# A two-layer hybrid trunk on eight cores: the order of weight loads during the first attention

## The edit

For the first layer, the first piece and `zb` are issued as before. Then the pieces follow one by one as TensorE frees the buffer, `("qkv", 0)` comes behind piece 2, and `zc` behind piece 4. Before, `zb`, `("qkv", 0)` and `zc` were all issued between piece 0 and piece 1. The second layer keeps its order.

```diff
                 if l == 0:
                     load_half(1, 0, None)
-                load(l, "zb")
-                load(l, ("qkv", 0))
-                w.wait_ge(*pe_a.at("kv_end", l))
-                load(l, "zc")
-                if l == 0:
+                    load(l, "zb")
                     for k in range(1, 8):
                         load_half(1, k, (1, k - 1))
+                        if k == 2:
+                            load(l, ("qkv", 0))
+                        if k == 4:
+                            w.wait_ge(*pe_a.at("kv_end", l))
+                            load(l, "zc")
+                else:
+                    load(l, "zb")
+                    load(l, ("qkv", 0))
+                    w.wait_ge(*pe_a.at("kv_end", l))
+                    load(l, "zc")
                 if l:
                     w.wait_ge(*pe_gdn.at("gab", l - 1))
```

## The computation

```
shift, scale, gate = split(silu(c) @ w_mod[l] + b_mod[l])     # w_mod: 1024 x 3072
h    = rms(x) * (1 + scale) + shift
proj = h @ w_in[l]                                            # all mixers' inputs
o_a  = attention(...)        # 8 heads; 256 cached + 1024 own keys
o_b  = gated_deltanet(conv(qkv), ...)
o_c  = chunk_mlp(cu, cv)
br   = [o_a * silu(z_a), o_b * silu(z_b), o_c * silu(z_c)]
y    = sum(sigmoid(gl) * (br @ w_branch[l])) @ w_o[l]
x    = x + gate * y
```

## Baseline

| what | value |
|---|---|
| time, median of three runs | 1588.44 us |
| lowest of them | 1586.79 us |
| profiled execution, its own time | 1590.54 us |
| its span (core 6, the slowest) | 1588.6 us |
| spans of the eight cores | 1578.3 to 1588.6 us |
| busy share: PE, DVE, ACT, POOL | 84%, 54%, 45%, 30% |
| chain that ended last, shares | PE 56%, DVE 16%, DMA 8%, issue 8%, ACT 7%, POOL 5% |
| in that chain, DMA wm<-w_mod | 2% |

### Profiler output for the unedited kernel

One profiled execution on the slowest core, in us unless ns is written; L12 is line 12 of the kernel. 1 busy time (PEld: TensorE's weight loads), 2 busy tenths in 40 slices (PEclk: granted clock), 3 DMA queues, 4 the chain that ended last, 5 costly groups with the idle time before them and its releaser, 6 DMA issues.

```text
span 1588.6 us, 35201 instructions; the slowest of 8 cores (1578.3 to 1588.6 us)
## 1 busy us (share of the span) xinstructions
PE 1329.2 (84%) x13172; PEld 823.8 (52%) x13172; DVE 859.5 (54%) x1517; ACT 715.3 (45%) x1460; POOL 471.1 (30%) x576
## 2 busy tenths in 40 slices
PE   4776699988689978699978769999887999759998
PEld 3444233556478867344444433345636788644443
DVE  1367388144646656335553768934473656552456
ACT  2467596454234443222234779936523544322220
POOL 1134101133466674200001340003336676630000
PEclk9899799989889999799999979999997999879999
DMA  9900843821000000745506007044200000053552
GB/s 185 185 22 12 106 55 44 107 28 14 14 3 16 17 2 15 120 64 70 80 1 118 20 14 89 1 58 66 28 1 15 8 11 16 16 84 63 80 80 106
DMA packets 83029, 80.73 MB, mean 51 GB/s; under 512 B 7856, under 2 KB 75440, under 8 KB 82864
## 3 DMA queue, kind: packets, MB, share of 16 engines
q0 software_dynamic: 62656, 58.04, 27.1%
q1 hardware_dynamic: 20208, 20.45, 4.4%
HBM read 125.76 MB, written 10.75 MB: 86 GB/s over the span
## 4 chain that ended last, share of the span: by engine, by line
PE 56%; DVE 16%; issue 8%; DMA 8%; ACT 7%; POOL 5%; DVEq 0%; SPq 0%; ACTq 0%; POOLq 0%
PE pp L805 8%; PE pp L449 4%; PE pp L800 4%; DVE scr L1339 4%; DVE arena L1159 4%; PE pp L715 4%; PE pp L709 3%; PE pp L578 3%; PE pp L815 3%; DMA wr<-w_in 3%; DMA x<-xin 2%; DMA wm<-w_mod 2%; PE ps L805 2%; PE pp L621 2%; DVE arena L1167 2%
## 5 line engine op out<-in xcount | busy, mean ns | idle before, releaser
L987 ACT ACTIVATE arena<-pp 128x1024 bf16<-128x1024 f32 x160 | 152.6, 1021 | 27.5 <-PE pp L531 27.0
L805 PE MATMUL pp<-hT,wr 128*128 128x512 bf16 x616 | 148.9, 385 | 3.7 <-DMA wr<-w_in 3.7
L1159 DVE TENSOR_TENSOR arena<-pp,arena 128x512 f32<-128x512 f32 (+2 forms) x125 | 81.7, 654 | 125.0 <-ACT arena L1137 120.6
L1644 POOL DMA_DIRECT2D wr<-w_in x32 | 28.3, 886 | 353.6 <-PE pp L800 90.2
L1339 DVE RECIPROCAL scr<-ps 64x512 f32<-64x512 f32 x32 | 107.4, 3355 | 32.4 <-PE ps L551 29.8
L1137 ACT ACTIVATE arena<-pp 128x512 f32<-128x512 f32 x77 | 46.0, 597 | 149.1 <-PE pp L805 149.0
L531 PE MATMUL pp<-arena 100*128 100x512 bf16 x320 | 99.2, 393 | 14.6 <-DVE brT L1159 6.9
L805 PEld LDWEIGHTS pp<-hT,wr 128*128 128x128 bf16 x616 | 60.7, 99 | 79.5 <-issue 8.8
L551 PE MATMUL ps<-arena 128*128 128x512 bf16 x320 | 97.8, 388 | 0.7 <-ACT arena L987 0.7
L1170 DVE TENSOR_REDUCE arena<-scr 128x8 f32<-128x768 f32 (+2 forms) x68 | 50.4, 741 | 71.7 <-ACT scr L1022 66.4
L1159 DVE TENSOR_TENSOR arena<-arena 128x512 f32<-128x512 f32 (+4 forms) x166 | 81.2, 508 | 7.5 <-DVE arena L1159 0.3
(11 more groups left out here) (351 smaller groups left out, 3100.4 us busy)
## 6 DMA issues: line engine op xcount, KB each, us to landing
wr<-w_in POOLq DMA_DIRECT2D x28, 1024.0 KB, 14.0
wm<-w_mod POOLq DMA_DIRECT2D x16, 512.0 KB, 7.1
wr<-w_br POOLq DMA_DIRECT2D x6, 1024.0 KB, 11.3
wr<-w_mod POOLq DMA_DIRECT2D x4, 1024.0 KB, 27.4
x<-xin SPq DMA_DIRECT2D x8, 512.0 KB, 28.7
wr<-w_o POOLq DMA_DIRECT2D x4, 1024.0 KB, 12.2
y<-x SPq DMA_DIRECT2D x8, 512.0 KB, 2.6
nckv<-arena SPq DMA_DIRECT2D x16, 128.0 KB, 1.7
```

The lines of the kernel that those rows point to most:

```text
L805: x = pe.matmul(out=gl[:], lhsT=wgp[:, kc, (oc_ % 4) * 128:(oc_ % 4 + 1) * 128], rhs=hT[:, kc, hf * 512:(hf + 1) * 512], start=(kc == 0), ...
L987: act.activation(out=PT[idx % 3], in_=SP2.tile("S", l, idx)[:], func=AF.Exp, scale=SC).then_inc(*act_attn.up(("PT", l, idx)))
L1159: return dve.tensor_tensor(out=out, in0=in0, in1=in1, op=op)
```

## Measured

The kernel now needs 0.59% less time.

| | before | changed |
|---|---|---|
| time, median | 1590.05 us | 1580.05 us |
| lowest | 1586.79 us | 1576.49 us |
| profiled execution, own time | 1590.54 us | 1576.49 us |
| its span, slowest core | 1588.6 us (core 6) | 1574.6 us (core 1) |

One run of the six of each kernel was a slow one (1657.88 and 1624.69 us) and is left out of the ratio of the times, which is 0.9941, 95% interval 0.9924 to 0.9958: 9.4 us less, between 6.7 and 12.1 us. The forecast time of 1575 us is missed by 5 us; the time lies inside the range.

A forecast was written before the change was run, and what follows sets the result against it. TensorE's 12.29 us wait for the second piece in the first layer's attention was taken to lie on the path to the end. Saving 12.3 us plus about 1 us of restart: 1588.4 - 13.3 = 1575 us, between 1569 and 1583.

The forecast's parts named there:

- The second piece lands in time: First layer's attention: with two loads gone from ahead, the second piece lands near 182.5 us, before TensorE wants it at 184.0.
- The fourth and the sixth have like margins: First layer's attention: these pieces, behind what is left of one 1 MB load, land in time like the second; no wait.
- The slow restart: TensorE restarts after the second-piece wait at granted clock 0.50 in 190 to 198; not stopping saves about 1 us more.
- The sum: Whole kernel: 12.3 us of wait and about 1 us of restart saved, 1588.4 - 13.3 = 1575 us.
- The way to end slower: First layer's attention: three pieces following a 1 MB load each lose some 5 us; with later transfers disturbed, 1591 us.

## Review

### Why the prediction was right in its mechanism and too high in its gain

**The main cause.** In the kernel before, TensorE stood 8.3 to 12.8 us on every core (mean 11.0 us) in the first layer's attention, for the second piece of the modulation weights, because three 1 MB weights stood ahead of it in one queue. The change takes two of them away, and the attention falls from 95.3 to 83.9 us on the mean of the cores; every other stage stays within 1.2 us. That it was the wait was shown by runs: with the loads in their old order and the pieces merely used later, the kernel took 12.7 us less than before; with only one of the two weights moved, it took 6.4 us less; with both moved weights issued behind the last piece, 12.3 us less.

**The second piece lands in time: right.** The forecast had it land near 182.5 us (its own terms, the issue at 175.41, about 1 us and 5.7 us, add up to 182.1), 1.5 us ahead of its use. It landed 7.0 us after its issue at 176.54, at 183.5, and was used at 184.97, on a core whose first piece was used 1.1 us later than on the core of the forecast. The Trainium skill (DMA: Bandwidth & Descriptors, section "Two DMAs through the same engine are not ordered") says that the descriptors of one queue on one DMA engine start in order. The traces agree: on the mean of the cores the piece lands after 19.5, 12.6 and 6.6 us with three, two and one weights ahead of it.

**"The fourth and the sixth have like margins": this step failed.** It was taken that what is left of a 1 MB load ahead of these pieces moves in time, as ahead of the second. But ahead of the second piece the queue had 14.1 us to work (first piece issued at 162.49, second at 176.54), ahead of the fourth only 9.5 us (third piece issued at 186.06, fourth at 195.59), for the same 1.5 MB. In these windows of the changed kernel (core 1; busy us of PE, PEld, DVE, ACT, POOL; granted clock; DMA share; GB/s) the queue is read:

```profile
186.00:188.00 2.00, 1.96 (x10) 0.76 (x9) 1.56 (x4) 1.75 (x3) 1.75 (x2) 1.00 0.00 0
188.00:190.00 2.00, 2.00 (x10) 0.71 (x9) 2.00 (x1) 2.00 (x3) 0.00 (x0) 1.00 0.38 44
190.00:192.00 2.00, 2.00 (x10) 0.74 (x9) 1.90 (x2) 2.00 (x3) 0.00 (x0) 1.00 1.24 130
192.00:194.00 2.00, 1.41 (x8) 0.48 (x6) 1.79 (x3) 1.40 (x3) 0.00 (x0) 1.00 1.21 133
194.00:196.00 2.00, 2.00 (x25) 0.95 (x24) 2.00 (x1) 1.70 (x2) 0.41 (x1) 1.00 1.11 108
...
204.00:206.00 2.00, 0.19 (x1) 0.00 (x0) 2.00 (x1) 1.02 (x1) 0.00 (x0) 1.00 0.42 59
206.00:208.00 2.00, 1.71 (x21) 0.97 (x22) 1.79 (x3) 0.11 (x1) 0.63 (x1) 0.88 0.00 0
208.00:210.00 2.00, 2.00 (x6) 0.76 (x5) 0.45 (x2) 1.32 (x2) 1.12 (x2) 0.50 0.02 0
210.00:212.00 2.00, 2.00 (x8) 0.79 (x7) 0.00 (x0) 1.39 (x2) 0.00 (x0) 0.77 1.06 121
```

The third piece is issued at 186.06, nothing has moved by 188, and up to 196 the queue moves (44 + 130 + 133 + 108) x 2 us = 0.83 MB of the 1.5 MB that are ahead. So 0.7 MB and the piece remain, and it lands 10.6 us after its issue; TensorE had reached it 2.1 us before. The sixth piece, behind `zc`, landed 8.2 us after its issue and was used 8.5 us after it, with no wait on this core, but a margin of 0.3 us. On another core of the same execution TensorE waited 0.8 us for the sixth piece, and in a second execution of the same kernel one core waited 2.8 us for it.

**The slow restart, about 1 us: too small, and it returns.** TensorE worked little from 204 to 206.3, and its granted clock was 0.88, 0.50 and 0.77 in the windows from 206 to 212: 2 us x (0.12 + 0.50 + 0.23) = 1.7 us lost, after a wait of 2.1 us. 0.50 is the lower of the two levels, 1.2 GHz. The chain of waits of the same kernel shows what that does to pairs of matmuls:

```profile
207.28 0.51 PE pp L531 x2
207.79 0.85 PE ps L551 x2
208.65 0.85 PE pp L531 x2
209.50 0.85 PE ps L551 x2
210.35 0.78 PE pp L531 x2
211.13 0.43 PE ps L551 x2
```

A pair takes 0.85 us and not 0.43 us. On two other cores of this execution, where TensorE waited 0.8 and 0.9 us, its granted clock stayed at 1.00. Before the change the mean wait of 11.0 us made the attention 13.0 us longer than the 82.3 us that it takes with both moved weights behind the last piece, so the restart cost about 2 us. The clock of that kernel's slowest core fits this: 0.50 and 0.53 in the windows 196 to 198 and 198 to 200, at most 1.9 us lost by the same sum, and 1.00 behind them.

**The sum.** The forecast saved 13.3 us. The whole cost of the waits was indeed about 13.0 us in the attention (95.3 - 82.3). That the two agree is partly luck: the wait was read on one core, 12.3 us where the mean is 11.0 us, and the restart was put at 1 us where it cost about 2 us. But the change leaves 1.6 us of the cost (83.9 - 82.3) in one profile and 3.9 us (86.2 - 82.3) in another. The two comparisons measured 9.4 us (6.7 to 12.1) and 10.7 us (8.7 to 12.7), while the kernel with both moved weights behind the last piece saved 12.3 us (10.0 to 14.5). These intervals overlap; it is the attention that tells the kernels apart. The term that was mis-sized is what is left at the fourth piece, and on some cores at the sixth, put at nothing: 1.6 to 3.9 us on the mean, restart included. The rest of the difference in gain lies within the intervals; a part of it may be that the slowest core sets the time, and which core that is changes with stages that vary by 1 to 6 us between cores. This was not shown. Of the 5 us by which 1580.05 us misses the forecast, some 1.6 us are not the change's: the sum started from 1588.4 us, and the median of six runs of the kernel before is 1590.05 us.

**The way to end slower**, with some 5 us lost at each of the pieces behind a 1 MB load, took place in small: in one profile TensorE waits 2.1 to 2.5 us for the fourth piece on three cores and 0.2 and 0.9 us on two others, and 0.8 us for the sixth on one; in another profile of the same kernel seven cores wait 0.5 to 3.3 us for the fourth piece, and one of them 5.9 us in all, for the second, the fourth and the sixth. That core's attention took 91.3 us, as much as the quickest core's before the change (91.4 us); on the mean of the cores the waits, 1.1 and 2.3 us, stay far below the 15 us that this way needed.

### What to carry to other kernels

A small load on which the next step of a loop hangs must not be issued behind bulk that is wanted only in the next stage: count the bytes ahead of it, divide by the rate that the trace shows, and compare with the time from its issue to its use. Do this for each load of the loop, since the queue has had a different time to drain ahead of each. Here the order with the least waiting kept one 1 MB weight, which had some 14 us to move, ahead of the second small load, and issued the other two behind the last one: seven of eight cores had no wait left, the eighth 0.6 us. Where the order of loads can't be changed, a later use of the same data can give as much: here 12.7 us with the old order.

### What the runs showed of the hardware

A wait of 2.1 us was enough to bring TensorE's granted clock to 0.50 for part of the next 6 us, so that it cost about 4 us in all (attention 86.3 us against 81.8 to 82.3 us on cores with waits of at most 0.2 us). Waits of 0.8 and 0.9 us on two other cores of the same execution left the clock at 1.00 and the attention at 83.6 and 83.4 us, and a wait of 12.3 us, before the change, cost about 2 us on top of itself, as the one of 2.1 us did. Also, the same loads in the same order landed on eight cores after 16.7 to 22.0 us (the second piece, with the pieces used later), so a margin of 1 to 2 us, read on one core, is none on the others.
